# Three routing projection blocks on the unnormalised residual, their factor applied at the copy

## The edit

The three first routing blocks take as operand c * x, split into high (`NH`) and low (`NL`) parts, written piece by piece within the output projection. They run together, step by step, in `unscaled_blocks`; after their first step come the sums of squares. In each step two more passes multiply the high and the low weights by the shift s, held as two columns (its high and low part). VectorE adds the two sums to a column, multiplies the block by r at the copy and adds the column. ScalarE's last two stores of the output projection, and the loads of keys and iota, come later than before. The other 13 blocks are as they were.

```diff
--- before.py
+++ after.py
@@ -375,6 +375,11 @@
         GST = place("gate_store", [P, 2, TOK], F32, A0 + 59136)
         assert A0 + 63232 <= Y2
 
+        NH = place("shifted_hi", [P, DC, TOK], F32R, A0 + 16384)
+        NL = place("shifted_lo", [P, DC, TOK], F32R, A0 + 32768)
+        QB = place("peer_q_bias", [P, 3], F32, A0 + 99392)
+        QP = place("peer_q_bias_parts", [P, 3, 2], F32, A0 + 99424)
+
         QT = place("peer_q", [P, 16, TOK], F32, A0)
         KEYS = place("peer_keys", [P, 16, P], F32, A0 + 32768)
         PS = place("peer_scores", [P, 16, P], F32, A0 + 40960)
@@ -726,6 +731,37 @@
                     for i in range(count):
                         n["freed"] += 1
                         owner[(b0 + i) % 4] = ("block_free", n["freed"])
+
+            def unscaled_blocks(count, hi, lo, ready):
+
+                u0, b0 = st.step // UNIT, st.block
+                for i in range(count):
+                    claim((b0 + i) % 4)
+                    claim(5 + i)
+                pe.wait_ge(sem("shift_parts"), 1)
+                for k in range(DC):
+                    ready(k)
+                    for i in range(count):
+                        if k == 0:
+                            pe.wait_ge(sem("lo_ready"), u0 + i + 1)
+                        slot, out, by_shift = (u0 + i) % RING, BANK[(b0 + i) % 4][:], BANK[5 + i][:, 0:2]
+                        wh, wl = HI[:, slot, k * P:(k + 1) * P], LO[:, slot, k * P:(k + 1) * P]
+                        pe.matmul(out, wh, hi(k), start=(k == 0), stop=False)
+                        pe.matmul(out, wh, lo(k), start=False, stop=False)
+                        pe.matmul(by_shift, wh, CP[:, k, 0:2], start=(k == 0), stop=False)
+                        pe.matmul(by_shift, wl, CP[:, k, 0:2], start=False, stop=(k == DC - 1))
+                        ins = pe.matmul(out, wl, hi(k), start=False, stop=(k == DC - 1))
+                        if k == DC - 1:
+                            ins.then_inc(sem("pe_steps"), UNIT)
+                    if k == 0:
+                        added_sums()
+                st.step += UNIT * count
+                st.told = st.step
+                st.block += count
+                for i in range(count):
+                    n["freed"] += 1
+                    owner[(b0 + i) % 4] = ("block_free", n["freed"])
+                    owner[5 + i] = ("block_free", n["freed"])
 
             def sum_pair(matrix, bank):
 
@@ -1135,11 +1171,11 @@
             for m in range(DC):
                 block_(DC, *x_ops(), ready=ready if m == 0 else None)
             n["square"] += DC - 1
-            added_sums()
+            unscaled_blocks(3, lambda k: NH[:, k, :], lambda k: NL[:, k, :], pieces_of(DC))
 
             ready = pieces_of(DC)
-            for m in range(16):
-                block_(DC, *x_ops(), ready=ready if m == 0 else None)
+            for m in range(3, 16):
+                block_(DC, *x_ops(), ready=ready if m == 3 else None)
             pe.wait_ge(sem("keys_loaded"), 16)
             pe.wait_ge(sem("block_free"), n["freed"])
             for t in range(TT):
@@ -1495,9 +1531,14 @@
                     squares_from.setdefault("wout2" if table else "wout1", []).append(n["square"])
                     square(src[:, m, :], TOK, "block_free", n["freed"])
                     if table:
-                        for _ in turns_at("wout2", m):
-                            save_rows("q")
+                        scaled_high(NH[:, m, :], src[:, m, :], COEF[:, 2, m:m + 1], "block_free", n["freed"])
+                        if m < DC - 1:
+                            for _ in turns_at("wout2", m):
+                                save_rows("q")
                 root(TOK)
+                if table:
+                    for _ in turns_at("wout2", DC - 1):
+                        save_rows("q")
 
             def bias(h):
 
@@ -1806,10 +1847,10 @@
             highs(XH, XF, DC, lambda c: MOD[:, 24 + c, 0:1])
             for m in range(16):
                 blocks(1)
-                if m == 0:
+                if m == 6:
                     act.dma_start(KEYS[:], a["keys"]).then_inc(sem("keys_loaded"), 16)
                     act.dma_start(IOTA[:], a["iota"]).then_inc(sem("iota_loaded"), 16)
-                else:
+                if m:
                     for _ in turns_at("wq", m - 1):
                         save_rows("q")
             for _ in turns_at("wq", 15):
@@ -2249,6 +2290,10 @@
             for i, (c0, who) in enumerate(((8, 0), (8, 1), (32, 0))):
                 link(dve.scalar_tensor_tensor(COEF[:, i, :], MOD[:, c0:c0 + 8, who], 1.0, norm[i],
                                               ALU.add, ALU.mult))
+            link(dve.tensor_copy(CP[:, :, 0:1], MOD[:, 24:32, 0:1]))
+            dve.tensor_tensor(CP[:, :, 1:2], MOD[:, 24:32, 0:1], CP[:, :, 0:1].bitcast(F32), ALU.subtract)\
+                .then_inc(sem("shift_parts"), 1)
+
             def residual_low(lo, name, hi):
 
                 def beside(c):
@@ -2582,6 +2627,8 @@
                                               ALU.mult, ALU.add))
                 if m < DC - 1:
                     add_square("wout2", m)
+                evacuated()
+                scaled_low(NL[:, m, :], HT[:, m, :], COEF[:, 2, m:m + 1], NH[:, m, :])
 
 
             rstd()
@@ -2593,7 +2640,14 @@
             for m in range(16):
                 for k in turns_at("wq", m):
                     turn_rows("q", k)
-                copy_blocks(QT, 1, first=m)
+                if m < 3:
+                    bank = done(DC)
+                    link(dve.tensor_copy(QP[:, m, :], BANK[5 + m][:, 0:2]))
+                    link(dve.tensor_tensor(QB[:, m:m + 1], QP[:, m, 0:1], QP[:, m, 1:2], ALU.add))
+                    link(dve.tensor_tensor(QT[:, m, :], bank[:], RSTD[:], ALU.mult))
+                    free(dve.tensor_scalar(QT[:, m, :], QT[:, m, :], QB[:, m:m + 1], None, ALU.add))
+                else:
+                    copy_blocks(QT, 1, first=m)
             dve.wait_ge(sem("iota_loaded"), 16)
             turns1 = turns0 + 12 + 4 + 4 + 2 * NAH * TT + 2
             def ordered(instructions):
```

## The program it belongs to

```python
x_next = x + g1 * token_mixer(h, p, attend_latent)
x_next = x_next + g2 * peer(modulate(x_next, p['norm2_g'], sh2, sc2), p)
# modulate: rms norm over the 1024 features, times norm2_g * (1 + sc2), plus sh2
# peer: q = modulated @ peer_w_q (1024 x 2048), scores of q against the keys,
#       the 16 best experts of each of 8 heads, their weights, then the experts
```

## Baseline

| what | value |
|---|---|
| median of 3 runs | 3641.23 us |
| the profiled execution, its time | 3648.06 us |
| its span | 3646.2 us |
| TensorE busy | 3494.0 us (96%) |
| VectorE, ScalarE, GpSimd busy | 58%, 38%, 50% |
| mean granted TensorE clock | 0.985 of full speed |
| granted clock, 2340 to 2355 us and 2370 to 2400 us | 0.50; 1.00 |
| one routing block late in the projection (copies start at 2426.05 and 2431.49) | 5.44 us |
| first and last copy of a routing block start | 2366.74, 2442.37 us |

### Profiler output for the unedited kernel

One profiled execution on the slowest core, in us unless ns is written; L12 is line 12 of the kernel. 1 busy time (PEld: TensorE's weight loads), 2 busy tenths in 40 slices (PEclk: granted clock), 3 DMA queues, 4 the chain that ended last, 5 costly groups with the idle time before them and its releaser, 6 DMA issues. The chain is left out here.

```text
span 3646.2 us, 49740 instructions
## 1 busy us (share of the span) xinstructions
PE 3494.0 (96%) x17499; PEld 2978.4 (82%) x17499; DVE 2110.0 (58%) x4225; ACT 1385.0 (38%) x1942; POOL 1837.8 (50%) x909
## 2 busy tenths in 40 slices
PE   8999999999999999999989999899999999999999
PEld 5777868777787788776767677689999999999999
DVE  4553165322235444226863455659999996777776
ACT  4333243332344322324223455323435554444443
POOL 5667434233244344332334212346656666788886
PEclk9999999999999999999999999999999999999999
DMA  6997545445467299332424213694459999899996
GB/s 235 372 377 263 174 151 186 127 145 177 128 224 239 96 296 291 107 104 87 133 80 135 80 66 107 221 334 167 161 172 350 346 347 341 330 392 382 391 382 230
DMA packets 458130, 813.81 MB, mean 223 GB/s; under 512 B 31544, under 2 KB 308984, under 8 KB 455322
## 3 DMA queue, kind: packets, MB, share of 16 engines
q1 hardware_dynamic: 278416, 436.07, 35.7%
q10 hardware_dynamic: 142666, 241.11, 18.7%
q0 software_dynamic: 36864, 134.23, 9.7%
HBM read 682.84 MB, written 195.56 MB: 241 GB/s over the span
## 5 line engine op out<-in xcount | busy, mean ns | idle before, releaser
L552 POOL TENSOR_TENSOR weights_lo<-weights_raw,weights_hi 128x1024 fp32r<-128x1024 f32 x649 | 1592.2, 2458 | 1737.4 <-ACT weights_hi L1258 1603.6
L630 PE MATMUL bank<-operand_hi,weights_hi 128*128 128x512 f32 (+1 forms) x2856 | 1086.6, 380 | 51.0 <-DVE operand_lo L2022 18.1
L632 PE MATMUL bank<-operand_hi,weights_lo 128*128 128x512 f32 (+1 forms) x2856 | 1063.1, 372 | 0.0
L631 PE MATMUL bank<-operand_lo,weights_hi 128*128 128x512 f32 (+1 forms) x2856 | 1062.6, 372 | 0.0
L1258 ACT ACTIVATE weights_hi<-weights_raw 128x1024 fp32r<-128x1024 f32 x649 | 683.4, 1056 | 819.8 <-PE bank L632 502.8
L630 PEld LDWEIGHTS bank<-operand_hi,weights_hi 128*128 128x128 f32 x2856 | 540.5, 189 | 138.6 <-DVE operand_lo L2022 20.3
L632 PEld LDWEIGHTS bank<-operand_hi,weights_lo 128*128 128x128 f32 x2856 | 540.0, 189 | 74.2
L631 PEld LDWEIGHTS bank<-operand_lo,weights_hi 128*128 128x128 f32 x2856 | 541.2, 189 | 71.4 <-issue 2.6
L630 PE MATMUL bank<-expert_hi,weights_hi 128*128 128x384 f32 x1024 | 345.1, 337 | 0.1
L632 PE MATMUL bank<-expert_hi,weights_lo 128*128 128x384 f32 x1024 | 344.9, 337 | 0.0
L631 PE MATMUL bank<-expert_lo,weights_hi 128*128 128x384 f32 x1024 | 344.9, 337 | 0.0
(11 more groups left out here) (408 smaller groups left out, 4869.1 us busy)
## 6 DMA issues: line engine op xcount, KB each, us to landing
weights_raw<-in_w_ffn_gu SPq DMA_DIRECT2D x132, 512.0 KB
expert_table_v<-in_w_peer_out SPq DMA_DIRECT2D x120, 512.0 KB, 5.4
weights_raw<-in_w_peer_ahead SPq DMA_DIRECT2D x120, 512.0 KB
weights_raw<-in_w_peer_out SPq DMA_DIRECT2D x120, 512.0 KB
expert_table_u<-expert_turned ACTq DMA_DIRECT2D x360, 128.0 KB, 4.7
expert_rows<-in_w_peer_ahead ACTq DMA_DIRECT2D x82, 512.0 KB, 6.9
peer_gates<-gate_stage SPq DMA_DIRECT2D x24, 1024.0 KB
expert_gates<-peer_gates ACTq DMA_DIRECT2D x16, 1536.0 KB
```

The costliest lines, as they stand in the source:

```text
L552: pool.tensor_tensor(LO[:, slot, :], RAW[:, slot, :], HI[:, slot, :].bitcast(F32), ALU.subtract).then_inc(sem("lo_ready"), 1)
L630: pe.matmul(out, wh, hi(k), start=(k == 0), stop=False)
L631: pe.matmul(out, wh, lo(k), start=False, stop=False)
L632: ins = pe.matmul(out, wl, hi(k), start=False, stop=(k == kc - 1))
```

## Measured

The edit hardly moved the run time (+0.21%).

| | before | changed |
|---|---|---|
| median | 3643.02 us (33 runs) | 3650.66 us (33 runs) |
| ratio to before, 95% interval | | 1.0021 (1.0015 to 1.0027) |
| the same in a later session | 3642.69 us (21 runs) | 3649.82 us (11 runs), 1.0022 (1.0013 to 1.0031) |
| profiled span | 3646.2 us | 3651.0 us |

The changed kernel is slower by 7.6 us, 0.21%; the interval, 5.5 to 9.8 us, reaches to both sides of the 7.3 us from which the text above says "slower". The forecast was 3642 us, 3635 to 3649.

A forecast was written before the change was run, and what follows sets the result against it. The prediction saw TensorE starved by a chain around the change: at most 6 to 9 us to win, late weights leaving 0 to 2, then a lag of about 5 us partly lost. Sum -2 to +5 us: 3642 us, range 3635 to 3649.

The forecast's parts named there:

- the lag behind the blocks: After the three first routing blocks, VectorE's pieces and first routing transpose come about 5 us later; part can reach the last copy.
- the stores ahead of the rounding: ScalarE's table stores, now before the rounding of the normalised pieces, delay VectorE's pieces and first routing transpose about 5 us.
- the sum: Whole change: 0 to 2 us gained before the fourth block, a lag partly lost behind it; together -2 to +5 us.
- The small passes: In the three first routing blocks, 48 added two-column passes cost TensorE 6 us by estimate, at most 9.1 us.
- The third block ended near 2370: First routing blocks before the change: 34 us from 2335.6 to 2370, against 25 to 28 us of new work.
- The third block's weights come near 2343 us: Third routing block: late weights hold TensorE, which restarts on the low clock; done about 2368 to 2370, gain 0 to 2 us.
- The DMA engines are full: Routing projection: with full DMA engines, part of the 5 us lag can reach the last copy; four banks hide it until then.
- The strongest way to a slower time: Routing projection: lag reaches the last copy whole, small passes take their full 189 ns: 3650 us; slower overall had 0.16.

The follow-up runs named there:

- the second trace: The changed kernel run again unaltered, for a second profile and for times beside another run: 3649.82 us, 1.0022 of before.
- the narrow rows: 19 expert-row loads in the routing projection bring 128 of 1024 columns: on the changed kernel 3637.33 us (0.9989), on the kernel before 3640.48 us (0.9995).

## Looking back

### Why the prediction was wrong

The forecast was 3642 us (3635 to 3649), most likely no change; measured are 3650.66 us, 7.6 us slower than before. **The main cause:** once TensorE is ahead, the stretch from the output projection to the experts ends with the chain of expert-row turns (load by DMA, transpose by VectorE, store by DMA), which fills the DMA engines, and the change did nothing to shorten that chain and put more on it. In the kernel before, that chain and TensorE's last pass ended together, 107.1 us after the last output pass. TensorE ended its routing projection 6.5 us earlier (100.2 us after the last output pass, 106.7 before), then waited 8.3 us for VectorE's last copy, which stands behind the last turn. With the row loads of the projection cut to an eighth, the changed kernel's first expert pass came 104.9 us after the last output pass instead of 114.4 and 117.2 in its two traces, and the kernel took 3637.33 us; the kernel before, cut in the same way, stayed at 112.9 us (111.7 whole) and took 3640.48 us. So in the stretch the change is worth 8 us where rows leave room, and costs 3 to 6 us where they don't; the medians show 3.2 us won and 7.6 us lost.

The step that failed is the lag behind the blocks, put at 5 us at most and laid to the stores ahead of the rounding. Those held the pieces for 3.0 us, but the first turn of rows in the routing projection came 1.1 us earlier than before, not 5 us later. In their place the runs show terms that the sum put at nothing: VectorE's column work in the first three copies (without it the last turn came 2.2 and 4.7 us earlier), TensorE's low clock after its idle time (1.6 and 1.9 us) and, shown only in part, the keys' load in the full stretch.

Point by point:

- *The small passes, 6 us by estimate, 9.1 at most.* Right. A step rose from 0.68 to 0.93 us, so 24 steps cost 6.0 us.
- *The third block ended near 2370, which leaves 34 us to win from.* Mis-sized: the fourth block's first pass started at 2371.45, 36.2 us after the last output pass.
- *The third block's weights come near 2343 us, TensorE restarts on the low clock, and 0 to 2 us remain of the gain.* This step failed in its size. The third block started 5.7 us after the last output pass, not over 7; TensorE did the first steps of the other two in between and idled 0.97 and 2.23 us. It did run on the low clock, but not for long: the mean granted clock of the next 15 us was 0.89, much as in the 15 us after its restart before (0.87). The three blocks were done after 29.7 us, not 32.4 to 34.4, and TensorE won 6.5 us (5.2 by the last routing pass of the second trace).
- *The stores that now stand ahead of the rounding make the normalised pieces and the first turn come 5 us later.* This step failed. VectorE did wait 2.95 us for the rounding, and from the root to the first tile 3.0 us more went by than before; but the root came 2.0 us earlier by the same mark, and the first tile's eight operations took 3.69 instead of 5.85 us. The first turn came at 29.2 instead of 30.3 us.
- *The DMA engines are full, part of a lag can reach the last copy, and the banks hide it from TensorE until then.* The mechanism was right, its source and its size were wrong. Between the first turn and the last, 19 loads and 22 stores of turns carry 21.5 MB, the weights of 13 blocks 6.8 MB, and in the changed kernel the keys 1.05 MB: 29.4 MB, by estimate. The windows have 29.5 MB at 379 GB/s, in 77.8 us (79.8 in the second trace); before, 28.1 MB at 372 GB/s, in 75.6 us. Two things of the change bear on this chain, the first of them shown only in part. The keys' load moved from a stretch with idle queues (34 GB/s between 2350 and 2360 us before) into the full one. And VectorE's column work in three copies (1.8, 2.9 and 1.0 us beyond a plain copy) held the turns 10 to 12 back; between 2360 and 2370 us the queues ran at 95 GB/s instead of 237 (which held the keys then). Most of that work is one small sum in each copy, 1.19, 2.32 and 0.41 us, which ends when GpSimd's lowering beside it ends. Without the column work the last turn came 2.2 and 4.7 us earlier; the median fell by 2.2 us, within the noise. With the keys back at their old place the median fell by 4 to 5 us and the turns took 76.4 us from first to last, though the one trace of it does not show a shorter stretch; keys loaded late in the kernel before made its turns 0.8 us longer and cost its time nothing (1.0001). That the prediction read the move of the keys in the diff and gave it no term is its plain omission.
- *Not foreseen at all: what idling costs behind.* After 8.34 us without work TensorE runs the scores on the low clock (mean 0.66 between 2440 and 2450 us), and from the last copy to the first expert pass 6.2 and 6.5 us pass instead of 4.6. That is 1.6 and 1.9 us more in the two traces. The Trainium skill, "TensorE: Matmul & The Clock Gate", section on the HAM clock gate, has the array fall from 2.4 to 1.2 GHz when it idles; the trace agrees, 5.69 us against 4.03 us for the same 32 passes.
- *The strongest way to a slower time: the lag reaches the last copy whole, with small passes at 189 ns: 3650 us.* That was the time, but the agreement is luck: the last copy came 1.1 and 3.6 us later and the low clock followed, while a small pass took 0.12 us and not 0.189, and TensorE was ahead all along.

In sum the traces show the stretch longer by 2.7 and 5.5 us: 1.1 and 3.6 us until the last copy, 1.6 and 1.9 us behind it. The medians differ by 7.6 us. Of the rest, 2 to 5 us, 0.3 us lies near 476 us, where VectorE splits the shift into two columns and TensorE waits 8.22 instead of 7.92 us. The remainder lies in no mark that one could name, and the narrow rows leave one of the same size and sign (8.0 us won in the stretch, 3.2 in the medians): what follows the first expert pass took 1200.2 and 1201.2 us against 1199.2, and other kernels of this study scatter from 1199.5 to 1200.6. Its cause is open.

### What to carry to other kernels

An engine with 96% busy time can have a second chain that ends with it; before work is taken off the busy engine, measure when every other chain of that stretch ends (here the last turn and the last pass, both at 107.1 us). A transfer that a change moves, because its buffer is needed, is a term of the sum like any instruction: look at the queue's GB/s where it was and where it goes. And where the saved time turns into idle time of TensorE, count the slow clock of what follows.

### What the runs showed of the hardware

- A pass of 2 columns costs 0.12 us of TensorE's time at the full clock, though its weight load's record is 0.19 us long: the two of a step add 0.25 us.
- VectorE's sum of two 128 x 1 columns took 0.41, 1.19 and 2.32 us in the changed kernel. The two long ones ended at 2368.21 and 2373.01 us, and GpSimd's lowering of weights, which had begun before them, at 2368.19 and 2372.99:

```profile
2365.79 2.40 POOL L557 TENSOR_TENSOR weights_lo<-weights_raw,weights_hi 128x1024 fp32r<-128x1024 f32 x1 [1.59 <-ACT weights_hi L1294]
2370.60 2.39 POOL L557 TENSOR_TENSOR weights_lo<-weights_raw,weights_hi 128x1024 fp32r<-128x1024 f32 x1 [2.41 <-ACT weights_hi L1294]
```

```profile
2370.69 2.32 DVE L2646 TENSOR_TENSOR peer_q_bias<-peer_q_bias_parts 128x1 f32<-128x1 f32 x1
2373.04 0.69 DVE L2647 TENSOR_TENSOR peer_q<-bank,reciprocal_root 128x512 f32<-128x512 f32 x1
```

  (GpSimd's timeline, then VectorE's.) All twelve such sums of the four traces that have them (0.41 to 2.32 us) end 0.01 to 0.02 us behind the GpSimd operation that was running. With GpSimd idle a two-operand VectorE operation of 128 x 8 took 0.17 us (at 472.52 us), and a transpose, of one operand, took 1.25 us beside GpSimd (at 2365.69 us) as it does elsewhere. So a VectorE operation of two operands in SBUF seems to wait for the end of a GpSimd operation of that kind, whatever its own size; no run here took GpSimd away to show it.
- The DMA queues held 397 to 412 GB/s in the five windows of 10 us from 2390 to 2440 us of the changed kernel, loads and stores together. The Trainium skill, "DMA: Bandwidth & Descriptors", Specifications, has about 358 GB/s as one core's share of HBM and 435 GB/s as the ceiling of the fabric; the trace goes beyond the first and stays under the second.
